# An encoder trunk on eight cores: the FFN's 256-column group first and plain, five groups by seven products in another order, another opening and FFN entry

### What does this kernel compute?

```python
def rms_norm(x, g):
    return x * rsqrt(mean(x * x, -1) + EPS) * g

def swiglu_ffn(h, w_gate_up, w_down):               # (512, 1024), (1024, 5632), (2816, 1024)
    gu = h @ w_gate_up
    g, u = gu[..., :D_FF], gu[..., D_FF:]
    return (silu(g) * u) @ w_down

for i in range(2):
    h = rms_norm(x, norm_mix[i])
    if i == 0:
        x = x + pool_mixer(h, ...)                  # windows 2, 4, 8, 16; four 256 x 256 products
    else:
        x = x + attention_mixer(h, ...)             # 8 query heads, 2 key heads, RMSNorm of q and k, rope
    x = x + swiglu_ffn(rms_norm(x, norm_ffn[i]), w_gate_up[i], w_down[i])
```

### What was edited?

The 256-column group becomes group 0 of layer 0's FFN, computed plainly, with its gate and up columns side by side in one 512-wide bank: 8 steps of 12 matmuls. The five 512-column groups follow, each by seven products, in the order A11, A12, S2, S1, S3, S4, A22. The plain group has two weight units in place of four, loaded in four DMAs of 512 KB, and the loads of group 1 into `raw[0]` and `raw[1]` no longer wait for a split. The queues of ScalarE and VectorE through the opening are rewritten: all pooled blocks are evicted by ScalarE, the last bias addition comes later, operand transposes alternate with plain steps, and the last six of them are spread over group 1's first two products. The position tables are loaded later. In the entry of layer 1's FFN the first transpose moves between the halves of the last projection, the first product can start on the high parts, and a table load and two splits move. Layer 1 keeps its old grouping (`LW`, `L0`).

```diff
-GW = [512] * (DFF // 512) + ([DFF % 512] if DFF % 512 else [])
-G0 = [512 * g for g in range(len(GW))]
+GW = [DFF % 512] + [512] * (DFF // 512)
+G0 = [sum(GW[:g]) for g in range(len(GW))]
 NG = len(GW)
+
+
+LW = [512] * (DFF // 512) + [DFF % 512]
+L0 = [512 * g for g in range(NG)]
...
-PLAIN = 4
+PLAIN = 2
...
-ORDER = (A11, S2, S1, S3, A12, S4, A22)
-TURNED = [(j, i) for i in (A11, A12, A21, A22, S2, S1, S4, S3) for j in range(2)]
-
-
-PLAIN_STEP = ((A11, 0, 0), (A12, 1, 0), (A21, 0, 4), (A22, 1, 4), (A11, 2, 0), (A12, 3, 0), (A21, 2, 2), (A22, 3, 2))
+ORDER = (A11, A12, S2, S1, S3, S4, A22)
+TURNED = [(j, i) for i in (A11, A12, A21, A22, S2, S1, S3, S4) for j in range(2)]
+
+
+PLAIN_STEP = ((0, 0), (1, 0), (0, 1), (1, 1), (2, 0), (3, 0), (2, 1), (3, 1))
...
-        return 4 * GW[0]
+        return 8 * GW[0]
...
-                eng.wait_ge(gu_done, (6, 8, 14, 16)[u])
+                eng.wait_ge(gu_done, (6, 8)[u])
...
+                elif m < 2:
+                    sp.wait_ge(raw_in[m], 16)
                 elif m < 4:
-                    is_split(sp, (0, 2, 1, 3)[m])
+                    is_split(sp, m - 2)
+                    if m == 2:
+                        sp.wait_ge(raw_in[m], 16)
...
+            def load_first(i):
+
+                w, b, k0 = GW[0], i % 2, 4 * (i // 2)
+                load(i, raw[2 + i // 2][:, 4 * w * b:4 * w * (b + 1)], gu_rows[0][:, k0:k0 + 4, b * DFF:b * DFF + w], w)
...
-            load_group(0, 0)
+            load_first(0)
+            load_first(1)
             sp.dma_start(gain_b[:, :], norm_ffn[0].unsqueeze(0).broadcast_to([P, D])).then_inc(gain_in, 16)
-            for r in (2, 1, 3):
-                load_group(0, r)
+            load_first(2)
+            load_first(3)
...
+                elif u == U_Q + 2:
+
+                    sp.wait_ge(dn_done, 16 * (NPART - 1) + 12)
...
-            def by_part(terms, u=None):
+            def by_part(terms, u=None, low=None, low_last=False):
 
                 for out, a, w, start, _ in terms:
                     pe.matmul(out, a[0], w[0], start=bool(start), stop=False, skip_group_check=True)
-                for out, a, w, _, _ in terms:
-                    pe.matmul(out, a[1], w[0], start=False, stop=False, skip_group_check=True)
-                if u is not None:
-                    is_split(pe, u)
-                for out, a, w, _, stop in terms:
-                    ins = pe.matmul(out, a[0], w[1], start=False, stop=bool(stop), skip_group_check=True)
+                for i, j in ((0, 1), (1, 0)) if low_last else ((1, 0), (0, 1)):
+                    if i == 1 and low is not None:
+                        pe.wait_ge(*low)
+                    if j == 1 and u is not None:
+                        is_split(pe, u)
+                    last = (i, j) == ((1, 0) if low_last else (0, 1))
+                    for out, a, w, _, stop in terms:
+                        ins = pe.matmul(out, a[i], w[j], start=False, stop=bool(last and stop), skip_group_check=True)
                 return ins
...
-                            evicted(2 * g + c)
+                            pe.wait_ge(pooled_act, 2 * g + c + 1)
...
+                if n < 6:
+                    pe.wait_ge(x_mixed, (1, 2, 2, 3, 3, 4)[n])
...
-                q, u, b = PLAIN_STEP[s]
+            def plain_step(s):
+
+                t, u = PLAIN_STEP[s]
+                q = (A11, A12)[u] if t < 2 else (A21, A22)[u]
                 pe.wait_ge(hi_done, u + 1)
-                pe.wait_ge(op_lo_done, TURNED.index((j, q)) + 1)
+                n = TURNED.index((t % 2, q)) + 1
+                pe.wait_ge(op_hi_done, n)
                 if s == 0:
                     pe.wait_ge(x_mixed, 1)
-                elif s == 4:
-                    pe.wait_ge(silu_a_done, j + 1)
-                whi, wlo = weights(u, GW[0])
-                by_part([(bank[:, b + j, 0:GW[0]], (op_hi[q][:, k, blk(j)], op_lo[q][:, k, blk(j)]),
-                          (whi[:, k, :], wlo[:, k, :]), s % 2 == 0 and k == 0, s % 2 == 1 and k == 3)
-                         for k in range(4)], u).then_inc(gu_done, 1)
-
-            def gate_up(g, q):
+                elif s == 1:
+                    pe.wait_ge(op_lo_done, 1)
+                whi, wlo = [w[:, :].rearrange("p (b k f) -> p b k f", b=2, f=GW[0]) for w in split_tile(u)]
+                out = bank[:, t, :].rearrange("p (b f) -> p b f", b=2)
+                by_part([(out, (op_hi[q][:, k, blk(t % 2)], op_lo[q][:, k, blk(t % 2)]),
+                          (whi[:, :, k, :], wlo[:, :, k, :]), u == 0 and k == 0, u == 1 and k == 3)
+                         for k in range(4)], u, (op_lo_done, n)).then_inc(gu_done, 1)
...
+                    for n in turns[j]:
+                        turn_op(n)
...
+            for step in range(len(PLAIN_STEP)):
+                plain_step(step)
+                turn_op(step + 2)
             for p in range(NPART):
                 for g in (2 * p, 2 * p + 1):
                     if g == 0:
                         continue
                     for i, q in enumerate(ORDER):
-                        gate_up(g, q)
-                        if i == 0 and g % 2 == 1:
-                            turn_act(g - 1, True)
+                        if g > 1:
+                            gate_up(g, q)
+                            if i == 0 and g % 2 == 1:
+                                turn_act(g - 1, True)
+                        elif i < 3:
+                            gate_up(g, q, (((10,), (11,)), ((12, 13), (14, 15)), ((), ()))[i])
+                            if q == S2:
+                                turn_act(0, False)
+                        else:
+                            gate_up(g, q)
+                            if q == S1:
+                                turn_act(0, True)
...
-            def project(i, halves):
...
+                if turned_between:
+                    by_part(terms(0), u)
+                    turn_h2(0)
+                    ins = by_part(terms(1))
+                else:
+                    ins = by_part(terms(0) + terms(1), u)
...
-            project(3, (1,))
+            project(3, (1,), True)
...
+                    pe.wait_ge(h2_hi_done, 1 if k0 == 0 else 2)
...
+                          k0 + k == 0, k0 + k == KC - 1) for k in range(n)], u,
+                        (h2_lo_done, 1 if k0 == 0 else 2) if g == 0 else None, low_last=f == 0).then_inc(fg_done, 1)
...
+                act.wait_ge(banded, c + 1)
+                nc.scalar.activation(pooled[:, c, :], bank[:, c, :], ACT.Copy).then_inc(pooled_act, 1)
...
+            gate_silu(0)
             operand_hi(4)
+            gate_silu(1)
             operand_hi(5)
-            gate_silu(0)
-            gate_silu(1)
+            split_hi(2)
             operand_hi(6)
             operand_hi(7)
-            split_hi(2)
             split_hi(3)
             gate_silu_bottom(0)
+            operand_hi(8)
             gate_silu_bottom(1)
-            operand_hi(8)
             operand_hi(9)
+            product_copy(1, 0)
+            operand_hi(10)
             split_hi(4)
-            for n in range(10, 16):
-                operand_hi(n)
+            product_copy(1, 1)
+            operand_hi(11)
             split_hi(5)
+
+            def product_silu(g, j):
+                w = GW[g]
+                act.wait_ge(gu_done, gu_count(g, A12, j))
+                nc.scalar.activation(bank[:, j, 0:w], bank[:, j, 0:w], ACT.Silu).then_inc(silu_a_done, 1)
+
+            product_silu(1, 0)
+            operand_hi(12)
+            operand_hi(13)
+            product_silu(1, 1)
+            operand_hi(14)
+            operand_hi(15)
+            split_hi(6)
...
+                elif (g, q) == (1, S1):
+                    turned_hi(0, True)
...
-            for t in range(1, NT):
+            for t in range(NT - 1):
                 biased(t)
...
             mixed(0)
             split_lo(0)
             dve.wait_ge(gain_in, 16)
             first_norm(0)
             mixed(1)
+            biased(3)
             mixed(2)
             operand_lo(0)
             first_norm(1)
-            first_norm(2)
             mixed(3)
             operand_lo(1)
+            first_norm(2)
+            operand_lo(2)
             split_lo(1)
-            operand_lo(2)
+            operand_lo(3)
             first_norm(3)
-            operand_lo(3)
             token_sums(0)
             operand_lo(4)
+            top_product(0)
             operand_lo(5)
             token_sums(1)
+            top_product(1)
             operand_lo(6)
+            split_lo(2)
             operand_lo(7)
-            split_lo(2)
+            first_sum(1)
+            operand_lo(8)
             split_lo(3)
-            operand_lo(8)
+            bottom_product(0)
+            bottom_product(1)
             operand_lo(9)
+            operand_lo(10)
             split_lo(4)
-            first_sum(1)
-            operand_lo(10)
             operand_lo(11)
-            top_product(0)
```

(83 more changed lines are left out.)

19 lines of the change are left out of this document (4 added, 15 removed).

### Where does the old version spend its time?

One profiled execution on the slowest core, in us unless ns is written; L12 is line 12 of the kernel. 1 busy time (PEld: TensorE's weight loads), 2 busy tenths in 40 slices (PEclk: granted clock), 3 DMA queues, 4 the chain that ended last, 5 costly groups with the idle time before them and its releaser, 6 DMA issues.

```text
span 565.4 us, 8094 instructions; the slowest of 8 cores (560.3 to 565.4 us)
## 1 busy us (share of the span) xinstructions
PE 550.0 (97%) x2754; PEld 461.4 (82%) x2754; DVE 387.6 (69%) x402; ACT 273.3 (48%) x323; POOL 82.6 (15%) x46
## 2 busy tenths in 40 slices
PE   6999999999999999999999999999899998999997
PEld 4878888888888888888888889988889776788886
DVE  1697555667524688965634758737789977988985
ACT  3455514434222336334213425457667668677762
POOL 3003060300061215300063031004003000000000
PEclk9899999999999999999999999999999999999999
DMA  8970520442600630463400502767465899999950
GB/s 197 266 264 1 131 93 1 153 146 79 217 4 0 180 118 2 154 205 102 135 1 0 148 3 72 224 158 226 150 197 175 244 316 315 310 307 335 333 185 37
DMA packets 41926, 87.41 MB, mean 155 GB/s; under 512 B 1696, under 2 KB 7072, under 8 KB 41888
## 3 DMA queue, kind: packets, MB, share of 16 engines
q1 hardware_dynamic: 41600, 86.64, 49.7%
q10 hardware_dynamic: 288, 0.27, 0.3%
HBM read 86.38 MB, written 0.52 MB: 154 GB/s over the span
## 4 chain that ended last, share of the span: by engine, by line
PE 84%; DVE 4%; ACT 3%; DMA 3%; issue 3%; SPq 2%; DVEq 0%; ACTq 0%
PE bank L552 25%; PE bank L558 25%; PE bank L554 25%; PE bank L545 5%; PE bank L564 4%; DMA gain_b<-norm_ffn 3%; ACT w_hi L958 1%; SPq L469 1%; DVE w_lo L1311 0%; DVE x L1387 0%; DVE ht_lo L1315 0%; SPq L463 0%; DVE kv_lo L1311 0%; SPq L435 0%; PE bank L822 0%
## 5 line engine op out<-in xcount | busy, mean ns | idle before, releaser
L1311 DVE TENSOR_TENSOR w_lo<-raw,w_hi 128x2048 fp32r<-128x2048 f32 (+1 forms) x59 | 135.6, 2304 | 64.8 <-ACT w_hi L958 64.8
L958 ACT ACTIVATE w_hi<-raw 128x2048 fp32r<-128x2048 f32 (+1 forms) x60 | 108.8, 1819 | 82.7 <-PE bank L558 74.3
L552 PE MATMUL bank<-w_hi,op_hi 128*128 128x512 f32 (+1 forms) x344 | 87.4, 376 | 0.0
L558 PE MATMUL bank<-w_lo,op_hi 128*128 128x512 f32 (+1 forms) x344 | 86.1, 372 | 0.0
L554 PE MATMUL bank<-w_hi,op_lo 128*128 128x512 f32 (+1 forms) x344 | 86.0, 372 | 0.0
L554 PEld LDWEIGHTS bank<-w_hi,op_lo 128*128 128x128 f32 x344 | 61.8, 188 | 11.4
L558 PEld LDWEIGHTS bank<-w_lo,op_hi 128*128 128x128 f32 x344 | 61.8, 188 | 11.3
L552 PEld LDWEIGHTS bank<-w_hi,op_hi 128*128 128x128 f32 x344 | 60.8, 189 | 10.4
L552 PE MATMUL bank<-w_hi,act_hi 128*128 128x512 f32 x176 | 48.6, 394 | 0.0
L554 PE MATMUL bank<-w_hi,act_lo 128*128 128x512 f32 x176 | 47.8, 389 | 0.0
L558 PE MATMUL bank<-w_lo,act_hi 128*128 128x512 f32 x176 | 47.7, 389 | 0.0
(11 more groups left out here) (204 smaller groups left out, 810.5 us busy)
## 6 DMA issues: line engine op xcount, KB each, us to landing
raw<-w_gu SPq DMA_DIRECT2D x28, 1024.0 KB, 8.3
raw<-w_down SPq DMA_DIRECT2D x14, 1024.0 KB, 8.5
in_op<-w_gu SPq DMA_DIRECT2D x12, 1024.0 KB, 13.5
raw<-w_qkv SPq DMA_DIRECT2D x6, 1024.0 KB, 7.6
in_op<-w_down SPq DMA_DIRECT2D x6, 1024.0 KB, 18.0
raw<-w_o SPq DMA_DIRECT2D x4, 1024.0 KB, 5.4
x<-x SPq DMA_DIRECT2D x4, 512.0 KB, 9.9
raw<-w_gu SPq DMA_DIRECT2D x4, 512.0 KB, 5.0
```

The costliest lines, as they stand in the source:

```text
L552: pe.matmul(out, a[0], w[0], start=bool(start), stop=False, skip_group_check=True)
L558: ins = pe.matmul(out, a[0], w[1], start=False, stop=bool(stop), skip_group_check=True)
L958: nc.scalar.activation(split_tile(u)[0][:, 0:n], source(u)[:, 0:n], ACT.Copy).then_inc(hi_done, 1)
L1311: nc.vector.tensor_tensor(lo[:, 0:n], source(u)[:, 0:n], hi[:, 0:n].bitcast(F32), ALU.subtract).then_inc(lo_done, 1)
```

### How long did it take before?

| | before |
|---|---|
| time, median of 2 runs | 565.8 us (565.19 to 566.4) |
| profiled execution: time / span of its slowest core | 566.96 us / 565.4 us |
| PE matmul busy | 550.0 us (97%), 2754 matmuls |
| DVE (VectorE) busy | 387.6 us (69%) |
| ACT (ScalarE) busy | 273.3 us (48%) |
| POOL (GpSimd) busy | 82.6 us (15%) |
| chain that ended last | PE 84%, DVE 4%, ACT 3%, DMA 3%, issue 3% |
| DMA | 87.41 MB, mean 155 GB/s |

### What was expected?

The prediction took TensorE's matmuls to set the time where the change acts. From 565.8 us it took 7.7 us of matmuls and 1.5 us of waits, added 2 us of new waits, and forecast 558.5 us, range 555 to 563.

### What happened to the run time?

New time over old: 1.005, so close to no change.

The kernel became slower: 570.03 us (median of 25 runs) against 567.33 us for the kernel before (24 runs). The ratio is 1.005, with a 95% interval of 1.004 to 1.0061. The forecast was 558.5 us, with a range of 555 to 563. Medians here are of all runs, and ratios of fast runs alone, against runs of the kernel before from the same session: in some executions, whatever the kernel, the cores of one die show a lower granted clock and the time is some per cent longer.

A forecast was written before the change was run, and what follows sets the result against it.

The forecast's parts named there:

- TensorE sets the time in layer 0, so its matmuls are what counts: From 60 to 100 us, TensorE's matmuls are busy every microsecond and VectorE about half, so matmul number and cost count.
- The change removes 7.7 us of matmuls: Layer 0's gate and up: 258 us of matmuls before, 250 us after, so 7.7 us less on the path.
- The FFN entry and the first pooled block save 1.5 us: Waits on h2t_lo (1.4 us), h (1.0 us) and VectorE (1.0 us): 1.5 of these 3.4 us counted as saved.
- 2 us of new waits in the opening: Plain group's matmuls halve from 51 to 26 us while VectorE must make the same operands: 2 us of new waits.
- No new waits in the later groups: After the opening, the later groups were counted as bringing no new waits.
- The strongest way to the other side: Banks must be read before A12 and S4 write; 3 us lost in each of five groups gives 573 us; no own chance.

### Why was the prediction wrong?

The main cause: in the new order TensorE waits for VectorE in every seven-product group of layer 0, 6.9 us in all, and two of these waits, of 2.0 us each, were followed by 3.4 us at half clock on six and on four of the eight cores, 1.6 us lost each time. VectorE is late there for two reasons. In its queue the low split of a weight unit stands ahead of the result that TensorE needs; at five waits, 2.9 us in all, that split takes its usual 2.29 us and is late by its place alone. And its operations with both inputs in SBUF stand still while GpSimd makes weight sums: at the wait for act_lo (the low part of the activations) the split took 5.72 us. With three results put ahead of a split in VectorE's queue (the products of the fifth group, an operand of the second, the sums after the product S3 in each seven-product group), and nothing else changed, the kernel went from a ratio of 1.005 to 0.9921 against the kernel before. With one of GpSimd's weight sums delayed in the last four groups, and VectorE's queue as it was, the wait for act_lo and its half clock went and the ratio fell to 0.9987.

That is not the whole. Even with the three results put first, layer 0's FFN is no shorter than in the kernel before: from its first gate and up matmul to the first of layer 1 it takes 356.3 us, against 355.1 (medians of the cores of one execution each). The work removed is worth 3.8 us and not 7.7, and the two waits for act_lo that remain take it back. The 0.8% by which that kernel is faster, where 1.3% was forecast, comes from the opening and from the entry of layer 1's FFN.

- *TensorE sets the time in layer 0, so its matmuls are what counts.* True of the kernel before, where core 2 shows no wait of TensorE in layer 0's FFN. After, TensorE stands still 6.9 us of the 361.9 us that core 2 spends on it. That VectorE was busy only half of the time was no margin: what counts is what stands at the head of its queue when TensorE needs a result.
- *The change removes 7.7 us of matmuls.* The direction was right, and the term was mis-sized: 3.8 us. A wide matmul costs 0.227 us from start to start and a narrow one 0.120, not 0.267 and 0.161. The busy time of a group divided by its count includes the overlap with the next group. So half the width costs 53%, not 60%, and the plain group's narrowness was not the loss it seemed. The Trainium skill says in "Trainium Kernel Development and Optimization", section "Performance Expectations", that matmul busy time is a bad metric for the distance to the roofline because matmuls are pipelined; here the same overlap spoiled the price of one matmul, by 18% for a wide and 34% for a narrow one.
- *The FFN entry and the first pooled block save 1.5 us.* Mis-sized, on the safe side: the entry and the FFN behind it gave 2.6 us. The opening gave 2 us in the median core (first plain matmul at 39.5 us against 41.6; 38.3 to 40.0 in the six variants of the changed kernel) and nothing in the slowest core of the profiled execution (42.9 against 42.5), where the clock stood at half for 10.2 us of the opening.
- *2 us of new waits in the opening.* The first two groups got 2.0 us for op_lo and 0.8 us for up_b. The waits were nearly as counted, and cost 3.1 us without the half clock; the half clock that followed on four cores, 1.6 us, was not in the sum.
- *No new waits in the later groups.* This is the step that failed, and it was stated without a reason. Four of the five waits for up_b and the 2.1 us for act_lo fell there, with a half-clock stretch on six of eight cores. Groups 2 and 3, with the same matmuls as before, went from 78.8 to 80.6 us, and groups 4 and 5 to 82.7 or 84.4.
- *The strongest way to the other side: A12 behind A11 and S4 behind S3 lose 3 us a group.* Half of it came true. S4, the product right behind S3, waits 0.5 to 0.8 us a group; A12 showed no wait of its own. The larger waits, for op_lo and act_lo, stood in no rival of the prediction.

The sum as measured, for the median core: 3.8 us less work; 8.8 us more for the waits in groups 0 to 5, worked out from the stages on cores without half clock (3.1 + 1.8 + 3.9, where 68.5, 78.8 and 78.8 are the stages without waits: 90.3 less 96 wide matmuls, and twice the time of groups 2 and 3 before); 0.5 us more in the down stages; 2.0 us for 10 half-clock stretches on 8 cores; 2.6 us less in the FFN entry and 2 us less in the opening. The 8.8 us are more than the 6.9 us shown as waits, since at each of the seven the last matmul is shown to end 0.16 us after the next could have started, and the first four wide matmuls after it take 1.00 us, not 0.91. The whole is 2.9 us more, against 2.7 us between the medians of the eight spans (562.8 and 565.5) and 2.7 us between the medians of the runs.

What stays open: what makes the same wait of 2.0 us bring half clock on some cores and not on others.

### What carries over to other kernels?

Price a matmul by the time from start to start in the timeline, not by busy time over count. When an engine off the critical path is busy half of the time, still ask, for each result that the critical engine will wait for, what stands ahead of it in that queue and what runs on GpSimd meanwhile: an order that fits by durations alone breaks where an operation with both inputs in SBUF meets a GpSimd sum. And a reordering that takes one wait away can push a sum into the next one, as with the sums after S3 put first (ratio 1.0041: five waits of 2.9 us in all gone, a new one of 1.7 us, and one of 2.1 us grown to 3.8), so read the neighbouring stages too.

### What did the runs show of the hardware that was not expected?

A VectorE subtraction of 128x2048 with both inputs in SBUF took 2.29 us alone and up to 5.99 us beside a GpSimd sum, and the profile counts all of it as busy; operations with one input in PSUM kept their 0.69 us. It holds both ways: a GpSimd sum of 4.62 us took 6.69 us when a split got in first.

A pause of TensorE of 2.0 us in the middle of dense work was followed by 3.4 us at half clock on six of eight cores at one place and on four of eight at another; with the sums after the product S3 put ahead of a split, all eight fell after a pause of 3.8 us.
